# Rows of the second norm transposed by DMA in passes 1 to 14 of a hybrid encoder layer, with shared PSUM banks and a reordered last pass

### Which function is being tuned?

```python
h = rmsnorm(x, g_mix)
z = h @ w_in + b_in                      # a_lin, a_gate, u, v: 512 each; two gates of 1024
glu = a_lin * sigmoid(a_gate)
yc = depthwise_causal(concat(conv_hist, glu), w_dw, b_dw)      # 31 taps
y_a = silu(layernorm(yc, ln_a_g, ln_a_b)) @ w_a_out + b_a_out
vn = layernorm(v, ln_v_g, ln_v_b)
y_b = (u * spatial_gating(vn, w_s, b_s)) @ w_b_out             # chunks of 128 rows
x = x + (sigmoid(g_a) * y_a + sigmoid(g_b) * y_b) @ w_o
h2 = rmsnorm(x, g_ffn)
gu = h2 @ w_ffn_in                                             # 2 x 2816
x = x + (silu(gu[..., :2816]) * gu[..., 2816:]) @ w_ffn_out
y = rmsnorm(x, g_final)
```

### Which lines change?

In passes 1 to 14 the rows of the second norm are transposed by DMA, issued by ScalarE: the transpose of a tile is issued after square and root of the next, and that of the last tile after v's bias has been written. TensorE's `hT2` groups of these passes go, and VectorE adds both halves of a tile before it normalises the one before. The `yt` and `sa` transposes are paired, two in one bank. `fo01` and `fo11` keep their bf16 copy in pass 0 (before: pass 2). In the last pass, the first two `wo` tiles run over the inner index together as VectorE delivers it, the second half of the feed-forward's output is done tile by tile, and each tile is normalised in two halves and stored at once by the sync engine's queue.

```diff
+        def hT2_by_dma(t):
+            return 0 < t < NIT - 1
...
-                order += [("hT2", *x) for x in T2 if x not in early_hT2(t)]
+                order += [("hT2", *x) for x in T2 if x not in early_hT2(t) and not hT2_by_dma(t)]
...
+        PLACE, HOLD = {}, []
+        for key in order:
+            second = key[0] in ("yt", "sa") and key[2] % 2 == 1
+            if not second:
+                HOLD.append([])
+            HOLD[-1].append(key)
+            PLACE[key] = len(HOLD) - 1
...
-            if name in ("fg1", "fg3", "fo01", "fo11"):
+            if name in ("fg1", "fg3"):
                 return min(2, NIT - 1)
...
+                if t + 1 < NIT:
+                    pe.wait_ge(s_mg, 8 * (ORD[M[-1]] + 1))
+                    together = []
+                else:
+                    together = tiles(t)[:2]
+                    banks = [take_bank("wo", m, 2 * i + h) for m, i in together for h in range(2)]
+                    for kc in range(8):
+                        pe.wait_ge(s_mg, 8 * ORD[M[-1]] + kc + 1)
+                        for a, (m, i) in enumerate(together):
+                            for h in range(2):
+                                ins = pe.matmul(psf(banks[2 * a + h]), lhsT=h_now[:, kc, tcol(m, i)],
+                                                rhs=(W1 if h else W0)[:, kc, :], start=(kc == 0),
+                                                stop=(kc == 7))
...
-                    for m, k in T2[-4:]:
-                        to_hT("hT2", m, k)
+                    if not hT2_by_dma(t):
+                        for m, k in T2[-4:]:
+                            to_hT("hT2", m, k)
                     v_groups(t + 1)
...
-                pe.wait_ge(ev_["hT2"], cnt("hT2", *T2[-1]))
+                if hT2_by_dma(t):
+                    pe.wait_ge(d_hT2, hT2_landed(t))
+                else:
+                    pe.wait_ge(ev_["hT2"], cnt("hT2", *T2[-1]))
...
+                    if h == 1 and t == NIT - 1:
+                        Wq = [weights(t, "fo1%d" % q) for q in range(3)]
+                        for m, i in T2:
+                            for j in range(NJ):
+                                ins = pe.matmul(psf(bank(st, m, i)), lhsT=RR[:, j, tcol(m, i)],
+                                                rhs=Wq[j // 8][:, j % 8, :], start=(j == 0),
+                                                stop=(j == NJ - 1))
+                            ins.then_inc(pe_[st], 1)
+                        continue
...
+            def h_transpose(t, m, i):
+                act.wait_ge(s_htm[1], tcnt(m, i))
+                act.wait_ge(pe_["wo"], cnt("wo", m, 2 * i + 1))
+                act.dma_start_transpose(out=hT[t % 2][:, :, tcol(m, i)],
+                                        in_=htm[:, HSLOT["hT2", m, i] % 4, :]).then_inc(d_hT2, 16)
...
-                for m, i in T2:
+                for a, (m, i) in enumerate(T2):
                     square(1, m, i)
                     root(1, [(m, i)])
+                    if hT2_by_dma(t) and a > 0:
+                        h_transpose(t, *T2[a - 1])
                 if t + 1 < NIT:
                     for m, i in early_hT2(t):
                         from_hT("hT2", m, i)
                     v_bias(t + 1)
-                for m, i in T2[-4:]:
-                    from_hT("hT2", m, i)
+                if hT2_by_dma(t):
+                    h_transpose(t, *T2[-1])
+                else:
+                    for m, i in T2[-4:]:
+                        from_hT("hT2", m, i)
...
+            def last_rows(m, i):
+                k = SLOTS[m][i]
+                for h in range(2):
+                    c = slice(h * 512, h * 512 + 512)
+                    dve.scalar_tensor_tensor(out=xa[:, k, c], in0=xa[:, k, c],
+                                             scalar=rs_[:, 2, k:k + 1], in1=gfb[:, c], op0=ALU.mult,
+                                             op1=ALU.mult).then_inc(s_ylast, 1)
...
                 for a, (m, i) in enumerate(T2):
                     add_wo(m, i, 0)
+                    if t + 1 == NIT or hT2_by_dma(t):
+                        add_wo(m, i, 1)
                     if a > 0:
                         inverse(1, [T2[a - 1]], tcnt(*T2[a - 1]))
                         normal(1, *T2[a - 1])
-                    add_wo(m, i, 1)
+                    if t + 1 < NIT and not hT2_by_dma(t):
+                        add_wo(m, i, 1)
...
+                        if h == 1 and t == NIT - 1:
+                            inverse(2, [(m, i)], NIT + i)
+                            last_rows(m, i)
-            y_normal(NIT - 1, 0)
...
+            for m, i in tiles(NIT - 1):
+                for h in range(2):
+                    sp.wait_ge(s_ylast, 2 * i + h + 1)
+                    sp.dma_start(out=yp[m * TP + i * 128:m * TP + (i + 1) * 128, h * 512:h * 512 + 512],
+                                 in_=xa[:, SLOTS[m][i], h * 512:h * 512 + 512]).then_inc(d_ylast, 16)
```

More of the change, by code:

```diff
@@ L249, in build_program @@
         d_xT = sem("d_xT")
+        d_hT2 = sem("d_hT2")
         d_x0 = [sem("d_x0_%d" % i) for i in range(5)]
@@ L254, in build_program @@
         d_yout = sem("d_yout")
+        d_ylast = sem("d_yout_last")
         d_state = sem("d_state")
@@ L273, in build_program @@
         s_yfin = sem("yfin")
+        s_ylast = sem("yfin_last")
         s_halo = sem("halo")
@@ L336, in build_program @@
             order += [("fo1", m, i) for m, i in T2]
-        PLACE = {key: g for g, key in enumerate(order)}
+        PLACE, HOLD = {}, []
[5 more added lines that the diff above has]
+            PLACE[key] = len(HOLD) - 1
         assert len(PLACE) == len(order)
@@ L355, in bank_free, with half, pair_ends, hT2_landed @@
                 return None
-            key = order[g - 8]
+            key = HOLD[g - 8][-1]
             return ev_[key[0]], CNT[key]
[L360 to L364, removed]
+        def half(stage, m, i):
+            return slice(512 * (i % 2), 512 * (i % 2) + 512)
+        def pair_ends(stage, m, i):
+            keys = HOLD[PLACE[stage, m, i]]
+            return len(keys) if keys[-1] == (stage, m, i) else 0
+        HSEQ = [("xT", m, i) for t in (0, 1) if t < NIT for m, i in tiles(t)]
+        for t in range(NIT):
+            HSEQ += [("hT2", m, i) for m, i in tiles(t)]
+            if t + 2 < NIT:
+                HSEQ += [("xT", m, i) for m, i in tiles(t + 2)]
         HSLOT = {key: g for g, key in enumerate(HSEQ)}
+        def hT2_landed(t):
+            return 16 * (tcnt(*tiles(t)[-1]) - tcnt(*tiles(0)[-1]))
         def xT_landed(t):
@@ L575, in conv_rows @@
                     for cc in range(4):
-                        ins = pe.transpose(out=psb(b)[:, cc * 128:(cc + 1) * 128],
+                        a = half("yt", m, i).start + cc * 128
+                        ins = pe.transpose(out=psb(b)[:, a:a + 128],
                                            in_=ycsb[:, cc, tcol(m, i)], identity=ident_b[:])
-                    ins.then_inc(pe_["yt"], 1)
+                    if pair_ends("yt", m, i):
+                        ins.then_inc(pe_["yt"], pair_ends("yt", m, i))
             def v_groups(t):
@@ L684, in tensor_program @@
                         for i in range(nt(m)):
-                            ins = pe.transpose(out=psb(b)[:, i * 128:(i + 1) * 128],
+                            a = half("sa", m, cc).start + i * 128
+                            ins = pe.transpose(out=psb(b)[:, a:a + 128],
                                                in_=yctm[:, SLOTS[m][i], cc * 128:(cc + 1) * 128],
                                                identity=ident_b[:])
-                        ins.then_inc(pe_["sa"], 1)
+                        if pair_ends("sa", m, cc):
+                            ins.then_inc(pe_["sa"], pair_ends("sa", m, cc))
                 Wb = weights(t, "b_out")
@@ L712, in tensor_program @@
                 W1 = weights(t, "wo1")
-                pe.wait_ge(s_mg, 8 * (ORD[M[-1]] + 1))
-                for m, i in tiles(t):
+                if t + 1 < NIT:
[11 more added lines that the diff above has]
+                                                stop=(kc == 7))
+                                if kc == 7:
+                                    ins.then_inc(pe_["wo"], 1)
+                for m, i in tiles(t)[len(together):]:
                     for h in range(2):
@@ L837, in yc_normal @@
                 act.wait_ge(s_lnb[1], tcnt(m, i))
-                act.activation(out=yctm[:, k, :], in_=psb(bank("yt", m, i))[:, 0:512],
+                act.activation(out=yctm[:, k, :], in_=psb(bank("yt", m, i))[:, half("yt", m, i)],
                                func=AF.Identity, scale=lr[:, 1, k:k + 1],
@@ L964, in scalar_program @@
                         act.activation(out=sa[:, cc, cols(m)],
-                                       in_=psb(bank("sa", m, cc))[:, 0:width(m)],
+                                       in_=psb(bank("sa", m, cc))[:, half("sa", m, cc)][:, 0:width(m)],
```

(18 more changed lines are left out.)

### What does the profiler show before the change?

How to read it: one execution, slowest core, us unless ns; L and a number is a source line. 1 busy time by engine, 2 the same in 40 slices (tenths; PEclk the granted TensorE clock), 3 DMA queues, 4 the chain that set the end, 5 groups by cost and what they waited for, 6 DMA issues and landing times.

```text
span 3447.3 us, 51661 instructions; the slowest of 8 cores (3422.8 to 3447.3 us)
## 1 busy us (share of the span) xinstructions
PE 3348.7 (97%) x16995; PEld 1577.1 (46%) x16995; DVE 2451.9 (71%) x4105; ACT 1181.2 (34%) x1928; POOL 128.2 (4%) x197
## 2 busy tenths in 40 slices
PE   7999999997999999999999999999999999999988
PEld 3555444443444444444444444444444444444433
DVE  4377677685887868778686877868687786868732
ACT  4431432414324242332415233241433324142321
POOL 1011010000000000000000000000000000000000
PEclk9999999999999999999999999999999999999999
DMA  9889699587474554646456474644647455454532
GB/s 213 172 172 191 226 194 228 165 174 217 148 235 149 165 212 157 226 151 211 169 164 221 144 233 155 190 185 164 220 145 239 148 183 195 161 186 162 197 115 112
DMA packets 192490, 628.49 MB, mean 182 GB/s; under 512 B 65933, under 2 KB 107973, under 8 KB 138599
## 3 DMA queue, kind: packets, MB, share of 16 engines
q1 hardware_dynamic: 66567, 465.68, 39.5%
q0 software_dynamic: 70000, 143.71, 17.4%
q10 hardware_dynamic: 55664, 15.80, 3.1%
HBM read 590.49 MB, written 64.53 MB: 190 GB/s over the span
## 4 chain that ended last, share of the span: by engine, by line
PE 89%; DMA 4%; ACT 3%; issue 2%; DVE 2%; POOL 0%; DVEq 0%; ACTq 0%; SPq 0%; POOLq 0%
PE ps L513 55%; PE ps L760 16%; PE ps L719 7%; PE ps L592 3%; PE ps L705 3%; PE ps L696 2%; DMA ring<-wscr 2%; PE ps L563 1%; DMA ring<-w_in 1%; PE ps L504 1%; ACT RR L808 1%; DVE st L1072 1%; ACT L964 1%; DMA ring<-w_ffn_in 1%; PE ps L668 0%
## 5 line engine op out<-in xcount | busy, mean ns | idle before, releaser
L513 PE MATMUL ps<-hT,ring 128*128 128x512 bf16 (+1 forms) x9792 | 2048.0, 371 | 31.7 <-DMA ring<-wscr 22.1
L513 PEld LDWEIGHTS ps<-hT,ring 128*128 128x128 bf16 x9792 | 935.4, 98 | 1121.2 <-issue 47.8
L1026 DVE SCALAR_TENSOR_TENSOR acc<-gl,wcol,acc 128x512 f32<-128x512 bf16 x1740 | 1188.0, 745 | 0.0
L760 PE MATMUL ps<-ring,RR 128*128 128x512 bf16 x2860 | 620.1, 379 | 0.1
L808 ACT ACTIVATE RR<-ps 128x512 bf16<-128x512 f32 x374 | 209.1, 580 | 818.5 <-PE ps L513 818.2
L760 PEld LDWEIGHTS ps<-ring,RR 128*128 128x128 bf16 x2860 | 279.7, 98 | 337.3 <-issue 0.3
L1278 DVE TENSOR_TENSOR RR<-ps,RR 128x512 bf16<-128x512 f32 x374 | 246.1, 663 | 234.4 <-PE ps L513 234.2
L788 ACT ACTIVATE junk<-xa 128x1024 bf16<-128x1024 f32 x135 | 142.6, 1057 | 770.0 <-DVE xa L1291 563.5
L808 ACT ACTIVATE RR<-ps,vcol 128x512 bf16<-128x512 f32 x340 | 216.1, 668 | 209.9 <-PE ps L513 209.4
L719 PE MATMUL ps<-ring,hT 128*128 128x512 bf16 x1040 | 228.8, 381 | 5.4 <-DVE hT L1240 5.4
L1224 DVE TENSOR_TENSOR hT<-ps,RR 128x512 bf16<-128x512 f32 (+1 forms) x136 | 90.1, 668 | 100.4 <-PE ps L696 100.3
(11 more groups left out here) (121 smaller groups left out, 1711.1 us busy)
## 6 DMA issues: line engine op xcount, KB each, us to landing
ring<-wscr SPq DMA_DIRECT2D x392, 1024.0 KB, 5.1
yp<-xa POOLq DMA_DIRECT2D x64, 512.0 KB, 6.8
xst<-xp POOLq DMA_DIRECT2D x15, 2048.0 KB, 20.4
xa<-xp POOLq DMA_DIRECT2D x15, 2048.0 KB, 12.8
wscr<-ring SPq DMA_DIRECT2D x27, 1024.0 KB, 8.7
ring<-wscr SPq DMA_DIRECT2D x30, 768.0 KB, 4.7
ring<-w_ffn_in POOLq DMA_DIRECT2D x40, 512.0 KB, 14.2
ring<-w_in POOLq DMA_DIRECT2D x16, 512.0 KB, 31.2
```

The source lines that it names most:

```text
L513: ins = pe.matmul(psf(b, width(m)), lhsT=W[:, kc, w0:w0 + 128], rhs=h[:, kc, cols(m)], start=(kc == 0), stop=(kc == 7))
L760: ins = pe.matmul(psf(b), lhsT=RR[:, j, tcol(m, i)], rhs=W[:, kk, :], start=(j == 0), stop=(j == NJ - 1))
L1026: dve.scalar_tensor_tensor(out=ycsb[:, cc, 0:TP] if k == KW - 1 else a, in0=src, scalar=w, in1=a, op0=ALU.mult, op1=ALU.add).then_inc(s_cv ...
```

### How fast was the old version?

| | |
|---|---|
| time, median of 3 runs | 3461.07 us (3448.45 to 3465.57) |
| the profiled execution: its time, its span | 3448.9 us, 3447.3 us |
| spans of the 8 cores | 3422.8 to 3447.3 us |
| TensorE busy | 3348.7 us, 97% of the span |
| VectorE, ScalarE busy | 2451.9 us (71%), 1181.2 us (34%) |
| share of TensorE in the chain that ended last | 89% |
| transposes of both norms on TensorE (L504) | 624 in 41.5 us, 22.8 us idle before them |
| adding a half tile of `wo` on VectorE (L1247), mean | 0.686 us |
| square of a tile on ScalarE (L788), mean | 1.057 us |
| store of a tile of the output by GpSimd's queue, issue to landing | 6.8 us |
| stretch 1201 to 1404 us (one pass) | TensorE busy 201.89 of 203 us, granted clock 1.00, DMA share 0.54 |
| stretch 412 to 615 us | granted clock 0.98, DMA share 0.89 |
| stretch 3231 to 3447 us (last pass) | TensorE busy 186.57 of 216 us, granted clock 0.94 |

### What did the forecast say?

The prediction took TensorE, busy for 201.89 of 203 us in the middle passes, to bound the kernel. Sum: 3461 - 27 (transposes) - 12 (banks) - 9 - 8 (last pass) + 13 (late landings) = 3418 us, range 3390 to 3446.

### Did it help?

Change in run time: +3.2%.

The changed kernel was slower: 3791.4 us at the median of 6 executions (3552.68 to 4111.04), beside 3457.99 us before (3448.45 to 3465.57). In four of the six, one die ran at a lower clock in the records; without those (3552.68 and 3586.06 us are left) the ratio is 1.0315, 95% interval 1.026 to 1.037, and every ratio that follows compares undisturbed executions. The profiled one took 3586.06 us, with cores between 3452.8 and 3584.4 us (before: 3422.8 to 3447.3 us).

The account below looks back on a forecast made before the run.

Parts of the forecast that it names:

- TensorE's removed transposes: Middle passes: the 32 transposes take 1.95 us a pass on TensorE; without them, 14 passes give 27 us.
- The last transpose: Second norm: issued behind v's bias near 1281, landing near 1286.5, while `v` groups occupy TensorE to about 1288.5; middle passes hide it.
- Passes 1 and 2: DMA engines busy for 0.89 of the stretch with weight conversion, so the last transpose's wait is not hidden: 10 us lost.
- stray late landings: Late landings of the transposes outside passes 1 and 2: 3 us lost.
- The strongest way to the other side: Transposes sharing with 1 MB loads land 4 to 5 us later: 3 us stalls, 14 passes, 25 us early; 3470 us; slower 0.04.
- The paired banks: First `bo` group no longer waits for ScalarE's late sigmoid, 0.84 us a pass; counted 0.8 us for 15 passes, 12 us.
- The last pass: Half of `wo` done as its input arrives saves about 9 us; half-tile normalisation and quicker store at the end, about 8 us.

### Why was the prediction wrong?

The forecast was 3418 us, between 3390 and 3446 us, for a kernel that came out 3.15% slower. **The main cause of the outcome is that the DMA transposes of the second norm ran beside a burst of 1 MB weight loads (the ring's), and there each slowed the other**: on the slowest core the feed-forward waited 178.5 us in 14 passes for them (58.0 us on the core that waited least). With the second norm's transposes put back on TensorE, and the rest kept, the kernel took 3413.04 us (ratio 0.9857); with the DMA transposes kept and only the weight loads behind the first held until they had landed, 3400.77 us (ratio 0.9821).

- *TensorE's removed transposes are worth 1.95 us a pass.* Nearly right. A middle pass took 202.60 us with them and 200.88 us without them and without the wait: 1.72 us.
- *The last transpose is issued near 1281, lands 5.5 us later, near 1286.5, and the `v` groups hide it with 2 us to spare.* This is the step that failed, at the landing. Ready time and issue were right: in the pass looked at, the last rows were ready within 0.2 us of the issue, and that 1.7 us before the `v` groups began. But 5.5 us was the median of the first norm's transposes, which run late in the feed-forward, where the ring loads 1 MB every 7 us. At the end of `wo`, two slots come free 1.7 us apart and two more at 7 us each, and the last transpose took 20.4 us. The kernel before already showed that burst, four loads between 1273 and 1290 us. Giving the 32.9 us maximum of that row to the early passes was right: its trace has it near 750 us, amid the conversion of the weights, and from 968 us on no transpose took more than 11.3 us. What those early landings showed was what a transpose takes beside several bulk transfers, and that is what the new place has in every pass.
- *Passes 1 and 2 cost 10 us, stray late landings 3 us.* Both were too small. On the slowest core passes 1 and 2 waited 29 us, and the twelve others 149 us. With the weight loads held, the wait of 16.5 us in pass 1 was the only one left.
- *The strongest way to the other side: the transposes land 4 to 5 us later than assumed, 3 us of waiting a pass, 3470 us.* It named the right partner, the weight loads, but a quarter of the waiting (3 us a pass, measured 12.7), and slower had a chance of 4%. The lateness it gives is about what plain sharing costs: a plain copy of the same bytes at the same place landed 7.1 us after issue at the median, 4.2 us more than its fastest, with no wait in the middle passes and 3402.85 us in all. The transposes landed after 12.6 us. The clock then took its part: granted at its lower level of 1.2 GHz during the wait, it made the matmuls that follow about 2 us longer in each pass.
- *The paired banks save 0.8 us a pass.* Mis-sized. With the second norm left on TensorE, the 0.84 us wait for the late sigmoid is gone, but waits of 0.29, 0.15 and 0.31 us for ScalarE stand in its place, and the pass is 0.37 us shorter (202.97 to 202.60 us).
- *The last pass saves 9 us around `wo` and 8 us at the end.* Right within 1 us: 30.6 to 22.6 us from the groups before `wo` to the feed-forward, and 16.3 to 8.4 us from the last matmul to the end.
- *Not in the sum:* keeping the bf16 copies of `fo01` and `fo11` in pass 0. Before, TensorE of the slowest core waited 22.1 us for ring loads from the bf16 copy, 5.4 us ahead of pass 2's `u` groups and 16.7 us ahead of pass 3's (on the other cores 0 to 11.6 us); with the second norm on TensorE and the rest of the change kept, at most 0.8 us of such waits is left on any core. No run changed this part alone, so that the earlier keeping removed them is not shown.

The terms nearly close. On the slowest cores: 178.5 us of waits on `hT`, 29 us of slower matmuls behind them and 3 us of waits for v's bias, which ScalarE writes between its issues, less 24 us of transposes (14 x 1.72), 17 us in the last pass, 22 us of ring waits and 5 us for the banks (14 x 0.37), make some 142 us; the spans differ by 3584.4 - 3447.3 = 137.1 us. The 5 us between them are not assigned.

What stays open: why a transpose beside two or more loads is slowed, and slows them, so much more than a copy is and does. And the cores differ (58.0 us of waits on core 0, 178.5 us on core 7) though they run one program; whether the neighbouring core's transposes take part was not tried.

### What carries over to other kernels?

A transfer's landing time belongs to the place where it was measured: before moving one, look at what the DMA queues carry in the new stretch, the largest burst first. Where a late transfer can stall the engine that bounds the kernel, order it against the bulk loads with a semaphore; here one wait on the ring's queue turned 3.15% slower into 1.8% faster, and the prefetch had the time to spare. For a small gain on a busy engine (under 2 us a pass here), take the landing time from the stretch whose traffic is most like that of the new place: here that was the early passes with up to 32.9 us, and not the median of 5.5 us over the span.

### What did the runs show of the hardware?

A 256 KB DMA transpose between two SBUF buffers took 3.0 us at best, as a plain copy of the same bytes did (2.9 us). Beside the 1 MB loads, in a middle pass of the changed kernel, it took 10.8 to 20.4 us and the loads up to 18.3 us, though together the four transposes and four loads are 5 MB. Between 600 and 3200 us the longest load took 27.7 us, and 12.0 us with plain copies in the transposes' place. ScalarE's issue of a transpose, 1.25 us when the queue is clear, then took 4.58 us for the last one of that pass and up to 17.1 us elsewhere.

The Trainium skill, "Advanced Engine Details and Errata", section "X-Bar Transpose (TRN2)", says that transpose DMAs are as fast as regular ones. The traces agree at the fastest landings (3.0 against 2.9 us) and differ beside bulk loads (12.6 against 7.1 us at the median of the slowest core), and there the measurement decides. The Trainium skill, "DMA: Bandwidth & Descriptors", section "Rules for kernel authors", says that DMAs issued from different engines run on the same 16 DMA engines and interleave; the slowed plain copies agree with it.
